# Pooled product of a token mixer written to two PSUM banks shared with its transposes, and its rows added in one later operation

## The chip, the cores and the metric

The kernel runs on one core of a Trainium2 chip. The metric is the device time of one execution in microseconds (us); the times shown are medians of several executions. TensorE is called PE in the profile, VectorE DVE, ScalarE ACT, GpSimd POOL, and the sync engine, which issues most transfers, SP.

## What is computed

One layer of an encoder with model width 1024: a pooling mixer, then a squared-ReLU MLP, each behind an RMS norm and added to the input, and a last RMS norm. It is applied to 2048 + 512 rows.

```python
def pool_mixer(h, w, scale):
    ...
    for g, win in enumerate(POOL_WINDOWS):          # 2, 4, 8, 16; 256 columns each
        ...
        mean = (jnp.take(csg, hi, axis=1) - jnp.take(csg, lo, axis=1)) / cnt
        outs.append(mean - hf[:, :, sl])
    d = jnp.stack(outs, axis=2).astype(h.dtype)
    y = jnp.einsum('bsgc,gce->bsge', d, w).reshape(B, S, D)
    return y * scale

x = x + pool_mixer(rms_norm(x, norm_mix_g[i]), pool_w, pool_scale)
a = jax.nn.relu(jnp.einsum('bsd,df->bsf', rms_norm(x, norm_mlp_g[i]), w_up))
x = x + jnp.einsum('bsf,fd->bsd', a * a, w_down)
return rms_norm(x, final_norm_g)
```

## The kernel before

The rows are worked through in five groups of 512 (`GROUPS`). Each group takes eight steps (`PAIRS`), so there are 40 steps; a step handles 512 of the 4096 hidden columns. Every float32 operand is split into a high part and a low remainder (for example `wu_hi`, `wu_lo`), and each product is made of three matmuls: high by high, high by low, low by high.

A step n of TensorE consists of four up tiles (`up_tile`, 24 matmuls each, into the two banks `up_ps`) and of the seven products of the step before (`product`, 12 matmuls each: P1, P5, P6, P3, P4, P7, P2 in that order), by which a 2 by 2 block product is formed with seven multiplications in place of eight. The products go to a ring of two pairs of PSUM banks (`ring_ps`, `ring_pair`). VectorE adds each pair to its accumulator (`evict`, line 832), and a product may start only when the pair it takes has been read, that is, when the eviction of the use before the last is done (semaphore `ring_read`). `ring_turns` lists which use of the ring is whose.

The mixer of group g + 1 runs inside group g. Its four windows w = 0 to 3 (256 columns each) are handled in the group's steps 3 to 6, one a step. In such a step TensorE first turns the window's normalized rows with eight transposes into the two banks `mix_ps` (`turn_window`, line 1198). ScalarE copies them out (`keep_turned`); later `turn_halos` puts four neighbour columns there. GpSimd makes the window sums, VectorE subtracts the own values (`subtract_own`, line 887), and ScalarE and VectorE split the result (`split_pooled`, lines 573 and 892) into `dt_hi` and `dt_lo`. After product P7 TensorE multiplies it with the pooling weights (`pool_out`, 24 matmuls of 256 columns at lines 1213 to 1215) in two halves, each of which takes a turn of the ring between P7 and P2. VectorE adds the halves to the rows `xr` (`add_pooled`, line 875).

The order of the work of each engine is written out by hand in `step` of that engine. The pieces that the prediction speaks of:

- On TensorE the end of a step is: P4, P7, `pool_out`, the up tile 4n + 3, P2; the next step begins with `turn_window` of the next window, then the up tile 4n + 4.
- On ScalarE the last up tile 4n + 3 is followed by relu (line 533), square (535), and the copy of the weights of tile 4n + 5 (`split_wu`, line 496).
- On VectorE the end of a step is: `split_wu(4n+4)` (line 756), eviction of P4, of P7, in the first group splits and sums of the down weights, `split_wu(4n+5)`, `sum_a(n, P5)` (line 809), eviction of P2, and the splits of the next step's products.

In the first group the down weights are also summed and split on ScalarE and VectorE and stored; from the second group on they are loaded ready-made from that store (`load_w`). At a group's boundary TensorE transposes the mixed rows (line 1239) into `mix_ps` as well.

Of the kernel before, what the change touches and what calls it, by code (L numbers as in the profile page):

```python
# [12 lines left out]
WINDOWS = 4  # L13
WC = D // WINDOWS
# [5 lines left out]
TT = GT // P  # L20
# [3 lines left out]
TURNS = CT + 1  # L24

FP = 4
PAIRS = F // (FP * P)
STEPS = GROUPS * PAIRS
# [10 lines left out]
P1, P5, P6, P3, P4, P7, P2 = range(7)  # L39
# [19 lines left out]
LAST = GROUPS - 1  # L59
# [7 lines left out]
WINDOW_STEP = 3  # L67
# [14 lines left out]
def ring_turns():  # L82

    turns, at = {}, 0
    for n in range(STEPS + 1):
        for k in range(NP if n > 0 else 0):
            turns[NP * (n - 1) + k] = at
            at += 1
            if k == P7 and n < STEPS and pooled_window(n) is not None:
                for half in range(2):  # L90
                    turns[(*pooled_window(n), half)] = at
                    at += 1
    return turns


def pooled_window(n):

    g, w = n // PAIRS, n % PAIRS - WINDOW_STEP
    return (g + 1, w) if g < LAST and 0 <= w < WINDOWS else None


TURN = ring_turns()


# [12 lines left out]
def build(nc, x, halos, w_up, w_down, pool_w, pool_scale, g_mix, g_mlp, g_fin, ends, bands, ident_in,  # L117
# [8 lines left out]
    with ctx:  # L126
# [6 lines left out]
        def sem(name):  # L133
            return ctx.enter_context(nc.semaphore(name))
# [24 lines left out]
        dt_hi = sb("dt_hi", [P, CT, GT], f32r)  # L159
# [95 lines left out]
        def ring_pair(r):  # L255
            return ring_ps[:, 2 * (r % 2):2 * (r % 2) + 2, :]
# [27 lines left out]
        ring_read = sem("ring_read")  # L284
        combined = sem("combined")
        p4_begun = sem("p4_begun")
        first_full = sem("first_full")
        first_read = sem("first_read")
        xr_in = [sem(f"xr_in{j}") for j in range(TT)]
# [67 lines left out]
        def _(sp):  # L357
# [41 lines left out]
                sp.dma_start(xh[:, :], halos[m]).then_inc(halo_in, 16)  # L399

            def load_pool_w(m, w):
                before = (m, w - 1) if w > 0 else (m - 1, WINDOWS - 1)
                if (*before, 1) in TURN:
                    sp.wait_ge(ring_full, TURN[(*before, 1)] + 1)
                sp.dma_start(pw_slot[:, :, :, :].rearrange("p s c e -> p (s c e)").bitcast(f32),
                             pw_cache[w]).then_inc(pw_slot_in, 16)

# [73 lines left out]
        def _(act):  # L481
# [91 lines left out]
                nc.scalar.copy(dt_hi[:, :, :], sums[w % 2][:, :, HALO:HALO + GT]).then_inc(dt_hi_done, 1)  # L573

            def mixed_stats(m):
                act.wait_ge(ring_read, TURN[(m, WINDOWS - 1, 1)] + 1)
                for j in range(TT):
                    if j > 0:
                        act.wait_ge(ms_m_done, TT * (m - 1) + j)
                    mean_square(xr[:, j, :], ms_m[:, j:j + 1]).then_inc(ms_m_done, 1)  # L580
# [170 lines left out]
        def _(dve):  # L751
# [47 lines left out]
            def sum_a(n, k):  # L799

                if not 0 <= n < STEPS:
                    return
                s = s_sum[:, :, :]
                before = {P5: NP * (n - 1) + P7, P6: NP * n + P5, P3: NP * n + P6, P7: NP * n + P3}[k]
                if before >= 0:
                    dve.wait_ge(a_lo_done, before + 1)
                if k == P5:
                    dve.wait_ge(sq_done, FP * (n + 1))
                    nc.vector.tensor_tensor(s, a_quad(n, 1, 0), a_quad(n, 1, 1), ALU.add).then_inc(s_done, 1)
                elif k == P6:  # L810
                    dve.wait_ge(s_done, 4 * n + 1)
                    nc.vector.tensor_tensor(s, s, a_quad(n, 0, 0), ALU.subtract).then_inc(s_done, 1)
                elif k == P3:
                    dve.wait_ge(s_done, 4 * n + 2)
                    nc.vector.tensor_tensor(s, a_quad(n, 0, 1), s, ALU.subtract).then_inc(s_done, 1)
                elif k == P7:
                    nc.vector.tensor_tensor(s, a_quad(n, 0, 0), a_quad(n, 1, 0), ALU.subtract).then_inc(s_done, 1)
# [49 lines left out]
                    nc.vector.tensor_tensor(p7, p7, p5, ALU.add).then_inc(combined, 1)  # L867

            def add_pooled(m, w):
                c = slice(w * WC, (w + 1) * WC)  # L870
                for half in range(2):
                    r = TURN[(m, w, half)]
                    rows = xr[:, 2 * half:2 * half + 2, c]
                    dve.wait_ge(ring_full, r + 1)
                    nc.vector.tensor_tensor(rows, ring_pair(r)[:, :, 0:WC], rows, ALU.add).then_inc(ring_read, 1)

            def first_add_pooled(w):
                c = slice(w * WC, (w + 1) * WC)
# [87 lines left out]
            def step(n):  # L966
                q0 = NP * (n - 1)
                g, s = n // PAIRS, n % PAIRS
                w = s - WINDOW_STEP
                windows = g < LAST and 0 <= w < WINDOWS  # L970
                split_wu(4 * n + 2)
                if n > 0:
                    evict(q0 + P1)
                    split_a(q0 + P6)
                    sum_a(n - 1, P3)
                    split_w(q0 + P3)
                    evict(q0 + P5)
                    split_a(q0 + P3)
                    sum_a(n - 1, P7)
                    split_w(q0 + P4)  # L980
                split_wu(4 * n + 3)
                if n > 0:
                    evict(q0 + P6)
                    split_a(q0 + P4)
                    split_w(q0 + P7)
                    evict(q0 + P3)
                    split_a(q0 + P7)
                    split_w(q0 + P2)
                if windows:
                    subtract_own(g + 1, w)  # L990
                    split_pooled(g + 1, w)
                split_wu(4 * n + 4)
                if n > 0:
                    evict(q0 + P4)
                    split_a(q0 + P2)
                    evict(q0 + P7)
                sum_w(n, P5)
                split_w(q0 + NP + P1)
                split_a(q0 + NP + P1)
                if windows:  # L1000
                    add_pooled(g + 1, w)
                split_w(q0 + NP + P5)
                sum_w(n, P7)
                sum_w(n, P6)
                split_wu(4 * n + 5)
                sum_a(n, P5)
                if n > 0:
                    evict(q0 + P2)
                split_a(q0 + NP + P5)
                if not is_boundary(n + 1):  # L1010
                    sum_a(n, P6)
                    split_w(q0 + NP + P6)
                    sum_w(n, P4)
# [147 lines left out]
        def _(pe):  # L1161
# [31 lines left out]
            def turn_window(m, w):  # L1193
                v = WINDOWS * (m - 1) + w
                pe.wait_ge(xw_done, NORMS * (v + 1))
                for c in range(CT):
                    for j in range(TT):
                        last = nc.tensor.transpose(mix_ps[:, c, j * P:(j + 1) * P],  # L1198
                                                   xw[:, j, c * P:(c + 1) * P], ident[:, :])
                    last.then_inc(x_turned, 1)  # L1200
# [8 lines left out]
            def pool_tile(j, dst, dt, pw, done):  # L1209
                r = slice(j * P, (j + 1) * P)  # L1210
                (hi, lo), (w_hi, w_lo) = dt, pw
                for c in range(CT):
                    nc.tensor.matmul(dst, hi[:, c, r], w_hi[:, c, :], start=(c == 0), stop=False)  # L1213
                    nc.tensor.matmul(dst, hi[:, c, r], w_lo[:, c, :], start=False, stop=False)  # L1214
                    last = nc.tensor.matmul(dst, lo[:, c, r], w_hi[:, c, :], start=False, stop=(c == CT - 1))  # L1215
                if done is not None:
                    last.then_inc(done, 1)

            def pool_out(m, w):
                v = WINDOWS * (m - 1) + w  # L1220
                pe.wait_ge(dt_lo_done, v + 1)
                pe.wait_ge(pw_slot_in, 16 * (v + 1))
                for half in range(2):
                    r = TURN[(m, w, half)]
                    pe.wait_ge(ring_read, r - 1)
                    for i in range(2):
                        pool_tile(2 * half + i, ring_pair(r)[:, i, 0:WC], (dt_hi, dt_lo),
                                  (pw_slot[:, 0, :, :], pw_slot[:, 1, :, :]), ring_full if i == 1 else None)

            def transpose(m, d):  # L1230
                if m is FIRST:
                    if d >= 6:
                        pe.wait_ge(h2_lo_done, d - 5)
                elif d < 2:
                    pe.wait_ge(ht_done, TURNS * WINDOWS * m)
                else:
                    pe.wait_ge(h2_lo_done, DT * m + d - 1)
                for j in range(TT):
                    last = nc.tensor.transpose(h2_bank(m, d)[:, j * P:(j + 1) * P],
                                               x1n[:, j, d * P:(d + 1) * P], ident[:, :])  # L1240
                last.then_inc(transposed, 1)
# [172 lines left out]
```

## Time and profile before

| | |
|---|---|
| median of 3 runs | 1790.6 us (1790.18 to 1791.56) |
| profiled execution | 1790.22 us |
| its span, first to last instruction | 1788.4 us |
| mean granted clock of TensorE | 0.996 |
| busy: TensorE, VectorE, ScalarE, GpSimd | 98%, 63%, 43%, 9% |

The profile is of one execution of its own; the span is shorter than its time by what lies around the program. A wait is put down to the event that came last. Matmuls are pipelined: one of 512 columns is shown with about 0.39 us, but one starts every 0.23 us, so stretches are measured here from start to start. The granted clock is a share of full speed; 1.00 is 2.4 GHz, the lower level of 1.2 GHz is 0.5, and a number between is a mean over a stretch with both.

### The profile page before, as it was taken

The page shows a single profiled execution, that of the slowest core. Times are in us where ns is not written, and L with a number is a line of the kernel's source. Part 1 is how long each engine was busy: PE and PEld are TensorE (multiplying, and loading weights), DVE is VectorE, ACT ScalarE, POOL GpSimd, SP SyncE. Part 2 cuts the span into 40 slices and gives each one's busy share as a digit, 9 for nine tenths or more (in the row PEclk, how much of TensorE's full clock was granted, in tenths as well). Part 3 has the DMA queues.
Part 4 walks back from the last instruction along what each step waited for, and adds up shares of the span by engine and source line. Part 5 has one row for each costly group of instructions (what it writes and reads, how often), then busy time and mean ns, then how long its engine had stood idle before and what let it go on. Part 6 is the DMA issues. An engine that isn't in the chain of part 4 may idle for free.

```text
span 1788.4 us, 20968 instructions
## 1 busy us (share of the span) xinstructions
PE 1756.3 (98%) x8156; PEld 1461.8 (82%) x8156; DVE 1122.7 (63%) x1178; ACT 761.4 (43%) x1186; POOL 158.7 (9%) x139
## 2 busy tenths in 40 slices
PE   8999999999999999999999999999999999999996
PEld 8888887778888888888888888888888888888885
DVE  6678888786555564765555647645556575445447
ACT  6556554554343335344333344343333543233232
POOL 4000112001001120010011200000112010000001
PEclk9999999999999999999999999999999999999998
DMA  7597766668856665668666555776665657666654
GB/s 266 218 348 281 265 252 242 245 263 326 307 212 224 223 224 212 247 242 295 243 223 223 213 212 204 280 295 223 224 224 212 235 205 273 240 223 239 233 202 163
DMA packets 80902, 432.67 MB, mean 242 GB/s; under 512 B 8860, under 2 KB 10780, under 8 KB 42916
## 3 DMA queue, kind: packets, MB, share of 16 engines
q1 hardware_dynamic: 57764, 347.44, 52.6%
q10 hardware_dynamic: 23040, 83.90, 13.8%
q8 instruction: 65, 1.06, 0.2%
q14 instruction: 33, 0.27, 0.0%
HBM read 360.00 MB, written 71.30 MB: 241 GB/s over the span
## 4 chain that ended last, share of the span: by engine, by line
PE 89%; DVE 6%; ACT 1%; DMA 1%; issue 1%; POOL 1%; ACTq 0%; SPq 0%; POOLq 0%; DVEq 0%
PE up_ps L1169 16%; PE up_ps L1171 16%; PE up_ps L1170 16%; PE ring_ps L1188 13%; PE ring_ps L1190 13%; PE ring_ps L1189 13%; DVE m_acc L832 1%; PE ring_ps L1213 1%; DVE w_slot L765 1%; PE ring_ps L1215 1%; PE ring_ps L1214 1%; DVE a_slot L773 1%; PE mix_ps L1198 1%; DVE wu_lo L756 1%; DMA wd_raw<-w_down 1%
## 5 line engine op out<-in xcount | busy, mean ns | idle before, releaser
L756 DVE TENSOR_TENSOR wu_lo<-wu_raw,wu_hi 128x1024 fp32r<-128x1024 f32 x158 | 195.8, 1239 | 579.7 <-ACT wu_hi L496 579.7
L1169 PE MATMUL up_ps<-h_hi,wu_hi 128*128 128x512 f32 x1280 | 501.4, 392 | 0.6 <-DVE h_lo L897 0.6
L1171 PE MATMUL up_ps<-h_hi,wu_lo 128*128 128x512 f32 x1280 | 498.5, 389 | 0.0
L1170 PE MATMUL up_ps<-h_lo,wu_hi 128*128 128x512 f32 x1280 | 498.5, 389 | 0.0
L533 ACT ACTIVATE a_raw<-up_ps 128x512 f32<-128x512 f32 x160 | 95.3, 596 | 509.0 <-PE up_ps L1171 509.0
L832 DVE TENSOR_TENSOR m_acc<-ring_ps,m_acc 128x1024 f32<-128x1024 f32 x245 | 298.6, 1219 | 18.8 <-PE ring_ps L1190 18.4
L1188 PE MATMUL ring_ps<-w_slot,a_slot 128*128 128x512 f32 x760 | 296.8, 391 | 1.1 <-DVE m_acc L832 1.1
L1190 PE MATMUL ring_ps<-w_slot,a_slot 128*128 128x512 f32 x760 | 295.9, 389 | 0.0
L1189 PE MATMUL ring_ps<-w_slot,a_slot 128*128 128x512 f32 x760 | 295.7, 389 | 0.0
L1171 PEld LDWEIGHTS up_ps<-h_hi,wu_lo 128*128 128x128 f32 x1280 | 240.2, 188 | 50.5
L1169 PEld LDWEIGHTS up_ps<-h_hi,wu_hi 128*128 128x128 f32 x1280 | 240.3, 188 | 49.4 <-DVE h_lo L897 1.2
L1170 PEld LDWEIGHTS up_ps<-h_lo,wu_hi 128*128 128x128 f32 x1280 | 240.4, 188 | 48.3
L525 ACT CAST a_slot<-s_sum 128x512 fp32r<-128x512 f32 x160 | 99.4, 621 | 278.4 <-PE ring_ps L1190 98.5
L1188 PEld LDWEIGHTS ring_ps<-w_slot,a_slot 128*128 128x128 f32 x760 | 142.6, 188 | 31.1 <-issue 1.5
L1190 PEld LDWEIGHTS ring_ps<-w_slot,a_slot 128*128 128x128 f32 x760 | 142.6, 188 | 29.9
L1189 PEld LDWEIGHTS ring_ps<-w_slot,a_slot 128*128 128x128 f32 x760 | 142.7, 188 | 29.2
L496 ACT CAST wu_hi<-wu_raw 128x1024 fp32r<-128x1024 f32 x160 | 165.4, 1034 | 0.0
L1188 PE MATMUL ring_ps<-w_more,a_slot 128*128 128x512 f32 x360 | 140.6, 391 | 0.1
L1190 PE MATMUL ring_ps<-w_more,a_slot 128*128 128x512 f32 x360 | 140.2, 389 | 0.0
L1189 PE MATMUL ring_ps<-w_more,a_slot 128*128 128x512 f32 x360 | 140.1, 389 | 0.0
L773 DVE TENSOR_TENSOR a_slot<-s_sum,a_slot 128x512 fp32r<-128x512 f32 x160 | 134.1, 838 | 3.4 <-ACT a_slot L525 3.4
L525 ACT CAST a_slot<-a_raw 128x512 fp32r<-128x512 f32 x120 | 74.5, 621 | 104.6 <-PE ring_ps L1190 104.5
(136 smaller groups left out, 1642.2 us busy)
## 6 DMA issues: line engine op xcount, KB each, us to landing
w_slot<-w_cache SPq DMA_DIRECT2D x134, 1024.0 KB, 5.1
w_more<-w_cache SPq DMA_DIRECT2D x90, 1024.0 KB, 5.1
wu_raw<-w_up ACTq DMA_DIRECT2D x160, 512.0 KB, 3.2
w_cache<-w_slot SPq DMA_DIRECT2D x56, 1024.0 KB, 4.9
wd_raw<-w_down SPq DMA_DIRECT2D x16, 1024.0 KB, 8.7
xr<-x SPq DMA_DIRECT2D x20, 512.0 KB, 7.6
out<-m_acc SPq DMA_DIRECT2D x20, 512.0 KB, 5.6
pw_slot<-pw_cache SPq DMA_DIRECT2D x16, 512.0 KB, 4.3
```

Of the source, the lines that this page charges most:

```text
L496: nc.scalar.copy(wu_hi[:, u % FT, :, :], wu_raw[:, u % FT, :, :]).then_inc(wu_hi_done, 1)
L525: nc.scalar.copy(a_slot[:, q % A_SLOTS, 0, :, :], a_source(q)).then_inc(a_hi_done, 1)
L533: nc.scalar.activation(a, up_ps[:, u % FT, :], ACT.Relu).then_inc(relu_done, 1)
L756: nc.vector.tensor_tensor(wu_lo[:, u % FT, :, :], wu_raw[:, u % FT, :, :], wu_hi[:, u % FT, :, :].bitcast(f32), ALU.subtract).then_inc(wu_ ...
L773: nc.vector.tensor_tensor(a_slot[:, i, 1, :, :], a_source(q), a_slot[:, i, 0, :, :].bitcast(f32), ALU.subtract).then_inc(a_lo_done, 1)
L832: nc.vector.tensor_tensor(dst, src, dst, ALU.add).then_inc(ring_read, 1)
L1169: nc.tensor.matmul(o, hi, h2_hi[:, d, :], start=(d == 0), stop=False)
L1170: nc.tensor.matmul(o, hi, h2_lo[:, d, :], start=False, stop=False)
L1171: last = nc.tensor.matmul(o, lo, h2_hi[:, d, :], start=False, stop=(d == DT - 1))
L1188: nc.tensor.matmul(dst, a_hi, hi, start=(k == 0), stop=False)
L1189: nc.tensor.matmul(dst, a_hi, lo, start=False, stop=False)
L1190: last = nc.tensor.matmul(dst, a_lo, hi, start=False, stop=(k == 1))
```

## The change

The pooled product is written into `mix_ps`, all four row tiles of 256 columns into the two banks, in place of two turns of the ring. One VectorE instruction over 4 x 256 columns adds them to `xr`, where two of 2 x 256 did. It stands behind `sum_a(n, P5)`, where the two stood behind the split of P1. Two new semaphores (`pool_full`, `pool_read`) take the place of the ring's in `load_pool_w`, `mixed_stats`, `add_pooled` and `pool_out`, and `turn_window` waits for `pool_read` for every window but the first of a group.

```diff
@@ ring_turns
-            if k == P7 and n < STEPS and pooled_window(n) is not None:
-                for half in range(2):
-                    turns[(*pooled_window(n), half)] = at
-                    at += 1
     return turns
-
-
-def pooled_window(n):
-
-    g, w = n // PAIRS, n % PAIRS - WINDOW_STEP
-    return (g + 1, w) if g < LAST and 0 <= w < WINDOWS else None
...
             def load_pool_w(m, w):
-                before = (m, w - 1) if w > 0 else (m - 1, WINDOWS - 1)
-                if (*before, 1) in TURN:
-                    sp.wait_ge(ring_full, TURN[(*before, 1)] + 1)
+                if WINDOWS * (m - 1) + w > 0:
+                    sp.wait_ge(pool_full, WINDOWS * (m - 1) + w)
...
             def mixed_stats(m):
-                act.wait_ge(ring_read, TURN[(m, WINDOWS - 1, 1)] + 1)
+                act.wait_ge(pool_read, WINDOWS * m)
...
             def add_pooled(m, w):
-                c = slice(w * WC, (w + 1) * WC)
-                for half in range(2):
-                    r = TURN[(m, w, half)]
-                    rows = xr[:, 2 * half:2 * half + 2, c]
-                    dve.wait_ge(ring_full, r + 1)
-                    nc.vector.tensor_tensor(rows, ring_pair(r)[:, :, 0:WC], rows, ALU.add).then_inc(ring_read, 1)
+                rows = xr[:, :, w * WC:(w + 1) * WC]
+                dve.wait_ge(pool_full, WINDOWS * (m - 1) + w + 1)
+                nc.vector.tensor_tensor(rows, mix_ps[:, :, :].rearrange("p b (i c) -> p (b i) c", c=WC), rows,
+                                        ALU.add).then_inc(pool_read, 1)
...
                 split_a(q0 + NP + P1)
-                if windows:
-                    add_pooled(g + 1, w)
                 split_w(q0 + NP + P5)
                 sum_w(n, P7)
                 sum_w(n, P6)
                 split_wu(4 * n + 5)
                 sum_a(n, P5)
+                if windows:
+                    add_pooled(g + 1, w)
                 if n > 0:
                     evict(q0 + P2)
...
             def turn_window(m, w):
                 v = WINDOWS * (m - 1) + w
                 pe.wait_ge(xw_done, NORMS * (v + 1))
+                if w > 0:
+                    pe.wait_ge(pool_read, v)
...
-                for half in range(2):
-                    r = TURN[(m, w, half)]
-                    pe.wait_ge(ring_read, r - 1)
-                    for i in range(2):
-                        pool_tile(2 * half + i, ring_pair(r)[:, i, 0:WC], (dt_hi, dt_lo),
-                                  (pw_slot[:, 0, :, :], pw_slot[:, 1, :, :]), ring_full if i == 1 else None)
+                for j in range(TT):
+                    pool_tile(j, mix_ps[:, j // 2, j % 2 * WC:(j % 2 + 1) * WC], (dt_hi, dt_lo),
+                              (pw_slot[:, 0, :, :], pw_slot[:, 1, :, :]), pool_full if j == TT - 1 else None)
...
                 elif d < 2:
-                    pe.wait_ge(ht_done, TURNS * WINDOWS * m)
+                    pe.wait_ge(pool_read, WINDOWS * m)
```

How the instructions move is seen at three places. The line numbers of the changed kernel are about ten lower than those before. First VectorE at the end of a windowed step of the second group, before (line 756 is `split_wu`, 832 an eviction, 773 a split of activations, 809 `sum_a`, 875 `add_pooled`):

```order
L756 TENSOR_TENSOR wu_lo<-wu_raw,wu_hi 128x1024 [waits wu_hi_done]
L832 TENSOR_TENSOR m_acc<-ring_ps,m_acc 128x1024 [waits ring_full]
L773 TENSOR_TENSOR a_slot<-a_raw,a_slot 128x512 [waits a_hi_done]
L832 TENSOR_TENSOR m_acc<-ring_ps,m_acc 128x1024 [waits ring_full]
L773 TENSOR_TENSOR a_slot<-a_raw,a_slot 128x512 [waits a_hi_done]
L875 TENSOR_TENSOR xr<-ring_ps,xr 128x2x256 [waits ring_full] x2
L756 TENSOR_TENSOR wu_lo<-wu_raw,wu_hi 128x1024 [waits wu_hi_done]
L809 TENSOR_TENSOR s_sum<-a_raw 128x512 [waits sq_done,a_lo_done]
L832 TENSOR_TENSOR m_acc<-ring_ps,m_acc 128x1024 [waits ring_full]
L773 TENSOR_TENSOR a_slot<-s_sum,a_slot 128x512 [waits a_hi_done]
```

and in the changed kernel:

```order
L747 TENSOR_TENSOR wu_lo<-wu_raw,wu_hi 128x1024 [waits wu_hi_done]
L823 TENSOR_TENSOR m_acc<-ring_ps,m_acc 128x1024 [waits ring_full]
L764 TENSOR_TENSOR a_slot<-a_raw,a_slot 128x512 [waits a_hi_done]
L823 TENSOR_TENSOR m_acc<-ring_ps,m_acc 128x1024 [waits ring_full]
L764 TENSOR_TENSOR a_slot<-a_raw,a_slot 128x512 [waits a_hi_done]
L747 TENSOR_TENSOR wu_lo<-wu_raw,wu_hi 128x1024 [waits wu_hi_done]
L800 TENSOR_TENSOR s_sum<-a_raw 128x512 [waits sq_done,a_lo_done]
L863 TENSOR_TENSOR xr<-mix_ps,xr 128x4x256 [waits pool_full]
L823 TENSOR_TENSOR m_acc<-ring_ps,m_acc 128x1024 [waits ring_full]
L764 TENSOR_TENSOR a_slot<-s_sum,a_slot 128x512 [waits a_hi_done]
```

The add is one row now and stands behind the second weight split and the sum, ahead of the eviction of P2. Second, TensorE from the end of product P2 of that step into the next step, before (line 1198 is `turn_window`, 1169 the first matmul of an up tile):

```order
L1188 MATMUL ring_ps<-w_slot,a_slot 128x512
L1189 MATMUL ring_ps<-w_slot,a_slot 128x512
L1190 MATMUL ring_ps<-w_slot,a_slot 128x512
L1198 MATMUL mix_ps<-ident,xw 128x128 [waits xw_done]
L1198 MATMUL mix_ps<-ident,xw 128x128 x7
L1169 MATMUL up_ps<-h_hi,wu_hi 128x512 [waits relu_done,wu_lo_done]
```

and in the changed kernel:

```order
L1177 MATMUL ring_ps<-w_slot,a_slot 128x512
L1178 MATMUL ring_ps<-w_slot,a_slot 128x512
L1179 MATMUL ring_ps<-w_slot,a_slot 128x512
L1189 MATMUL mix_ps<-ident,xw 128x128 [waits pool_read,xw_done]
L1189 MATMUL mix_ps<-ident,xw 128x128 x7
L1158 MATMUL up_ps<-h_hi,wu_hi 128x512 [waits relu_done,wu_lo_done]
```

No instruction has moved there; the first transpose waits for `pool_read` as well. Third, TensorE at the beginning of `pool_out`, before:

```order
L1189 MATMUL ring_ps<-w_more,a_slot 128x512
L1190 MATMUL ring_ps<-w_more,a_slot 128x512
L1213 MATMUL ring_ps<-pw_slot,dt_hi 128x256 [waits ring_read,pw_slot_in,dt_lo_done]
L1214 MATMUL ring_ps<-pw_slot,dt_hi 128x256
L1215 MATMUL ring_ps<-pw_slot,dt_lo 128x256
```

and in the changed kernel:

```order
L1178 MATMUL ring_ps<-w_more,a_slot 128x512
L1179 MATMUL ring_ps<-w_more,a_slot 128x512
L1204 MATMUL mix_ps<-pw_slot,dt_hi 128x256 [waits pw_slot_in,dt_lo_done]
L1205 MATMUL mix_ps<-pw_slot,dt_hi 128x256
L1206 MATMUL mix_ps<-pw_slot,dt_lo 128x256
```

The wait for the ring is gone from its first row (and from the 13th, where the second half began); the waits for the weights and for `dt_lo` are left.

## Rows read from the trace of the kernel before

**Rows 1.** The page, part 1: busy time, share of the span, instructions of each engine.

```profile
PE 1756.3 (98%) x8156; PEld 1461.8 (82%) x8156; DVE 1122.7 (63%) x1178; ACT 761.4 (43%) x1186; POOL 158.7 (9%) x139
```

**Rows 2.** Waits of TensorE: total us, times, longest; the two largest.

```profile
PE ring_ps L1213 <- DVE m_acc L832: 5.7, 2, 4.0
PE mix_ps L1239 <- DVE h_lo L897: 4.4, 5, 1.9
```

**Rows 3.** Timeline of TensorE, group one, windows 2 and 3: start, duration, [idle before].

```profile
271.21 0.36 PE L1213 MATMUL ring_ps<-pw_slot,dt_hi 128*128 128x256 f32 x1 [1.74 <-DVE m_acc L832]
...
274.38 0.40 PE L1169 MATMUL up_ps<-h_hi,wu_hi 128*128 128x512 f32 x1
...
320.49 0.52 PE L1213 MATMUL ring_ps<-pw_slot,dt_hi 128*128 128x256 f32 x1 [3.96 <-DVE m_acc L832]
...
324.95 0.40 PE L1169 MATMUL up_ps<-h_hi,wu_hi 128*128 128x512 f32 x1
```

**Rows 4.** Timeline of VectorE in the same two windows.

```profile
266.61 1.23 DVE L892 TENSOR_TENSOR dt_lo<-sums,dt_hi 128x1024 fp32r<-128x1024 f32 x1 [1.12 <-ACT dt_hi L573]
...
282.30 1.23 DVE L756 TENSOR_TENSOR wu_lo<-wu_raw,wu_hi 128x1024 fp32r<-128x1024 f32 x1 [1.83 <-ACT wu_hi L496]
...
315.89 1.23 DVE L892 TENSOR_TENSOR dt_lo<-sums,dt_hi 128x1024 fp32r<-128x1024 f32 x1 [1.11 <-ACT dt_hi L573]
...
319.13 1.22 DVE L832 TENSOR_TENSOR m_acc<-ring_ps,m_acc 128x1024 f32<-128x1024 f32 x1
```

**Rows 5.** Stretches: us, TensorE busy (instructions), granted clock, transfers' share, GB/s.

```profile
316.40:320.40 4.00, 0.14 (x1) 1.00 0.96 344
320.50:324.80 4.30, 4.30 (x23) 0.60 0.96 402
379.70:382.00 2.30, 2.30 (x14) 1.00 0.00 0
```

**Rows 6.** Timeline of TensorE in group two, window 1.

```profile
585.19 0.28 PE L1213 MATMUL ring_ps<-pw_slot,dt_hi 128*128 128x256 f32 x1
...
586.51 0.29 PE L1215 MATMUL ring_ps<-pw_slot,dt_lo 128*128 128x256 f32 x1
...
588.21 0.40 PE L1169 MATMUL up_ps<-h_hi,wu_hi 128*128 128x512 f32 x1
...
593.69 0.39 PE L1188 MATMUL ring_ps<-w_slot,a_slot 128*128 128x512 f32 x1
...
596.42 1.03 PE L1198 MATMUL mix_ps<-ident,xw 128*128 128x128 f32 x8
```

**Rows 7.** Timeline of ScalarE in that window.

```profile
593.89 0.60 ACT L533 ACTIVATE a_raw<-up_ps 128x512 f32<-128x512 f32 x1 [5.82 <-PE up_ps L1171]
...
595.06 1.03 ACT L496 CAST wu_hi<-wu_raw 128x1024 fp32r<-128x1024 f32 x1
```

**Rows 8.** Timeline of VectorE in that window.

```profile
596.12 1.23 DVE L756 TENSOR_TENSOR wu_lo<-wu_raw,wu_hi 128x1024 fp32r<-128x1024 f32 x1 [7.03 <-ACT wu_hi L496]
597.27 0.69 DVE L809 TENSOR_TENSOR s_sum<-a_raw 128x512 f32<-128x512 f32 x1
597.87 1.22 DVE L832 TENSOR_TENSOR m_acc<-ring_ps,m_acc 128x1024 f32<-128x1024 f32 x1
```

**Rows 9.** The page, part 5: evictions with accumulation (busy, mean ns, idle before).

```profile
L832 DVE TENSOR_TENSOR m_acc<-ring_ps,m_acc 128x1024 f32<-128x1024 f32 x245 | 298.6, 1219 | 18.8 <-PE ring_ps L1190 18.4
```

**Rows 10.** Line 875 by itself: ns min/median/max, first and last start.

```profile
L875 DVE TENSOR_TENSOR xr<-ring_ps,xr x32: 679/684/692, 183.2 to 1373.5; 128x512 f32<-128x512 f32 x32
```

**Rows 11.** Timelines of TensorE and VectorE in group four, end of window 2.

```profile
1336.50 1.03 PE L1198 MATMUL mix_ps<-ident,xw 128*128 128x128 f32 x8
...
1337.95 1.22 DVE L832 TENSOR_TENSOR m_acc<-ring_ps,m_acc 128x1024 f32<-128x1024 f32 x1
```

**Rows 12.** Timeline of TensorE at the first boundary.

```profile
379.65 1.32 PE L1239 MATMUL mix_ps<-ident,x1n 128*128 128x128 f32 x8 [1.94 <-DVE h_lo L897]
```

More of the change, by code:

```diff
@@ L286, in build @@
         p4_begun = sem("p4_begun")
+        pool_full = sem("pool_full")
+        pool_read = sem("pool_read")
         first_full = sem("first_full")
```

## The prediction

> **What bounds the kernel now.** I read the page first, then TensorE's waits, then the timelines of TensorE, VectorE and ScalarE in the steps that carry a mixer window. TensorE is busy for 98% of the span [rows 1], so the rest of the program counts only where TensorE waits for it. The list of its waits is short [rows 2]: 5.7 us before the first product of `pool_out` (line 1213), in two waits, both ended by VectorE's accumulation at line 832, and 4.4 us at group boundaries, which the change does not touch. So what the change can win lies in `pool_out`, and what it can lose is any new wait of TensorE, since TensorE has no slack to repay one.
>
> The timelines show the two waits [rows 3]: 1.74 us in window 2 and 3.96 us in window 3 of the first group, where VectorE also splits the down weights and is late. What ended the second was the eviction of P4, started at 319.13 for 1.22 us [rows 4]: it ended at 320.35 and TensorE started at 320.49, so a release costs 0.14 us. After that wait the mean granted clock was 0.60 over `pool_out`, so mostly at the lower of its two levels (1.2 and 2.4 GHz), against 1.00 during it [rows 5], and the 24 matmuls took 324.95 - 320.49 = 4.46 us. In a later group the same 24 matmuls take 588.21 - 585.19 = 3.02 us [rows 6]; the first 11 intervals take 586.51 - 585.19 = 1.32 us, 0.12 each, so without a stop in the middle 24 would take 2.88 us. The 0.14 us between is the second half's wait for the ring.
>
> **What the change removes.** Pooled tiles no longer take ring turns, so both ring waits of `pool_out` go; its data wait, for `dt_lo`, stays. Window 2 of the first group: `dt_lo` was written by 266.61 + 1.23 = 267.84 [rows 4], long before TensorE came, so all 1.74 us go, and 274.38 - 271.21 - 2.88 = 0.29 us in the product itself: 2.03 us. Window 3: `dt_lo` ends at 315.89 + 1.23 = 317.12, releasing TensorE at 317.26. TensorE went idle at 320.49 - 3.96 = 316.53, so 0.73 us of wait remains, now on `dt_lo`, and 3.23 go. The clock should then hold, which gives 4.46 - 2.88 = 1.58 more: 4.81 us. The other 14 windows give the 0.14 us of the second half each (slightly low for the first two): 1.96 us. Removed: 2.03 + 4.81 + 1.96 = 8.8 us. What is late next in that place is the P4 eviction for product P2, but P2 follows a whole up tile of about 5.5 us (593.69 - 588.21 [rows 6]), so it is done by then.
>
> **What it adds.** The mix banks now have three users in turn: the transposes of `turn_window`, the halos, and the pooled tiles. So `turn_window` of the next window (line 1198) waits until `add_pooled` has read the banks. That add has also moved: behind `split_wu(4n+5)` and `sum_a(n, P5)` on VectorE, as the order rows of the change show. VectorE works in order, so the chain to TensorE is: the step's last up tile ends; ScalarE applies relu and square and copies the next weights; VectorE subtracts them, makes the sum, makes the add; TensorE may turn. TensorE has only product P2 to do meanwhile.
>
> In a later group [rows 6, 7, 8]: P2 starts at 593.69 and the next `turn_window` at 596.42, so the cover is 2.73 us. Relu starts at 593.89, the copy at 595.06, the subtraction at 596.12, the sum at 597.27, and the slot behind the sum, where the P2 eviction stands now, opens at 597.87. The add takes that slot. For its length the nearest row is line 832 with 1.22 us: as many elements, out of PSUM and added to SBUF [rows 9]. Two of today's half-size adds at 0.684 us make 1.37 us [rows 10], which is the other end; I take 1.22, since one instruction of 1,024 elements is what is issued. So 597.87 + 1.22 + 0.14 = 599.23, against 596.42: **2.81 us of wait per window**, 2.96 at the other end. The chain's links stand at the same distances in every window: the last such one gives 1337.95 + 1.22 + 0.14 - 1336.50 = 2.81 [rows 11]. The first group is no exception, as there too VectorE stands idle, 1.83 us in window 2, before line 756 of that place [rows 4].
>
> How often: the wait is there for w > 0, so in windows 1, 2 and 3 of four groups, 12 times. After window 3 comes a step without `turn_window`, and nothing on TensorE asks for the banks until the boundary. 12 x 2.81 = **33.7 us** (35.5 at the other end).
>
> Small edits. One add in place of two takes 0.15 us less of VectorE; VectorE idles 7.03 us in the same step of a later group [rows 8], so it is worth nothing, and if that idle were gone it would be worth 16 x 0.15 = 2.4 us at most. The eviction of P2 and the split of P5 come 1.2 us later; they are needed by the next step's second product, which stands behind a turn, an up tile of about 5.5 us and a product of 2.73 us, and without that cover they would cost 1.2 us a window. The weight load of the pool on the sync queue waits for the same event under another name, and the queue's order is unchanged: nothing. ScalarE's statistics wait for the last add, in a later step: nothing.
>
> **Sum.** The profiled execution took 1790.22 us (span 1788.4 and 1.8 around it), 0.4 below the median of the runs, 1790.6. 1790.2 - 8.8 + 33.7 = **1815.1 us**, so 1815.
>
> **The clock.** After the idle of 3.96 us the mean clock of the next 4.3 us was 0.60 [rows 5]. After one of 1.94 us at a boundary [rows 12] it was 1.00 in the next 2.3 us [rows 5]. The new wait of 2.81 us lies between; I take it as held, because it is closer to the gap that held, and its cost if not is rival A. The Trainium skill, page "TensorE: Matmul & The Clock Gate", section "Why this matters for your kernels", warns against idle gaps between bursts of matmuls because the array then falls back to the slow clock. [...]
>
> **Rivals.** A: the clock falls after the new waits. One fall cost 1.58 us above; 12 make 19.0, so 1834 us, and a few of them lie between. For it: the 3.96 us row. Against it: the 1.94 us row.
>
> B: the stalls of the first group come back elsewhere, because VectorE is as late as before and only the place of the wait moves (to product P2, or to `dt_lo` in every window). Then 8.8 us are not won: 1824 us. Against it: P2's cover of 5.5 us, and `dt_lo` at 267.84 in window 2.
>
> C, the other side: the add gets ahead of the chain. What decides is when it ends. If it ended within 2.73 - 0.14 = 2.59 us of P2's start, TensorE would not wait, and the time would be 1790.2 - 8.8 = 1781.4 us; break-even is a wait of 8.8 / 12 = 0.73 us, or an add that ends 2.1 us sooner than I worked out. For it: VectorE idles 7.03 us just before [rows 8] and the pooled tiles are complete by 588.2, so there was room for an early add. Against it: the order of VectorE's instructions puts the add after the subtraction that ends this idle time, and an engine that runs in order cannot pull it forward.
>
> D: the change doesn't do what it says, because TensorE makes up for the wait. It has 4.4 us of boundary waits [rows 2] that could shrink; even all of them leave 1810.7 us.
>
> **How the numbers follow.** Forecast 0.70, A 0.18, B 0.05, D 0.02, C 0.03, and 0.02 for a mix near no change. A difference under 0.2%, 3.6 us, cannot be told from none. The range goes from 1809, a little under D, to 1834, the whole of A, and takes in B and the dearer add (1817). Slower 0.95, same 0.02, faster 0.03.
>
> **What would show it.** Right: the waits of TensorE list the turning transposes behind the add, 12 times, about 2.8 us each; line 1213's wait shrinks to under 1 us in one window; the add takes 1.22 us. Wrong: no such wait or one under 1 us; granted clock below 1.00 after it (A); new idle time before product P2 in the first group (B).

## The result and the profile after

The changed kernel takes 1820.8 us (median of five, 1818.2 to 1825.1) against 1790.6: a ratio of 1.0171, interval 1.0155 to 1.0187. The forecast was slower, 1815, in a range of 1809 to 1834. The profiled execution took 1818.15 us, with a span of 1816.3.

The page's first line and TensorE's waits of the changed kernel (total us, times, longest), to be read beside [rows 1, 2]:

```profile
PE 1758.3 (97%) x8156; PEld 1461.4 (80%) x8156; DVE 1120.4 (62%) x1162; ACT 762.9 (42%) x1186; POOL 158.9 (9%) x139
```

```profile
PE mix_ps L1189 <- DVE xr L863: 32.0, 12, 2.7
PE mix_ps L1227 <- DVE h_lo L886: 3.8, 5, 1.8
...
PE mix_ps L1204 <- DVE dt_lo L881: 0.6, 1, 0.6
```

TensorE is busy for 2 us more in a span that is 28 us longer: it stands idle. The wait on the evictions (5.7 us in rows 2) is gone, and 0.6 us on `dt_lo` is left of it. In its place stands the wait of the turning transposes (line 1189, 1198 before) for the new add (line 863), 12 times.

One of the 12, in group two, window 1, TensorE first (line 1204 begins `pool_out`, 1158 the up tile, 1177 product P2):

```profile
588.46 0.28 PE L1204 MATMUL mix_ps<-pw_slot,dt_hi 128*128 128x256 f32 x1
...
591.33 0.39 PE L1158 MATMUL up_ps<-h_hi,wu_hi 128*128 128x512 f32 x1
...
596.82 0.39 PE L1177 MATMUL ring_ps<-w_slot,a_slot 128*128 128x512 f32 x1
...
602.36 1.07 PE L1189 MATMUL mix_ps<-ident,xw 128*128 128x128 f32 x8 [2.66 <-DVE xr L863]
```

then VectorE in the same place:

```profile
599.25 1.23 DVE L747 TENSOR_TENSOR wu_lo<-wu_raw,wu_hi 128x1024 fp32r<-128x1024 f32 x1 [8.77 <-ACT wu_hi L487]
600.39 0.68 DVE L800 TENSOR_TENSOR s_sum<-a_raw 128x512 f32<-128x512 f32 x1
601.00 1.22 DVE L863 TENSOR_TENSOR xr<-mix_ps,xr 128x1024 f32<-128x1024 f32 x1
```

P2 starts at 596.82, and with its 2.73 us the transposes could start at 599.55; they start at 602.36, 2.81 us later, as worked out. The add ends at 602.22, 0.14 us before. VectorE idled 8.77 us ahead of this chain, with the pooled tiles complete from 591.3 on. `pool_out` takes 591.33 - 588.46 = 2.87 us, against 3.02 [rows 6].

In the first group, window 2 has no wait left ahead of `pool_out`. Window 3, TensorE, to be read beside [rows 3]:

```profile
323.02 0.38 PE L1204 MATMUL mix_ps<-pw_slot,dt_hi 128*128 128x256 f32 x1 [0.65 <-DVE dt_lo L881]
...
325.97 0.40 PE L1158 MATMUL up_ps<-h_hi,wu_hi 128*128 128x512 f32 x1
```

Its wait is 0.65 us where it was 3.96, and the product takes 2.95 us where it took 4.46: the clock held.

The clock after the new waits, changed kernel, three stretches after the start of the transposes (us, TensorE busy, granted clock, transfers' share, GB/s):

```profile
602.80:606.00 3.20, 3.20 (x18) 1.00 0.30 128
...
1266.30:1269.50 3.20, 3.20 (x14) 0.60 0.35 146
1315.60:1318.80 3.20, 3.20 (x14) 0.60 0.35 148
```

After 10 of the 12 waits of this execution the clock held; after two of them, equal in length, it fell. What a fall costs is read from the start of the transposes to the first product behind the next up tile (line 1177), here where the clock held and where it fell:

```profile
608.76 0.39 PE L1177 MATMUL ring_ps<-w_slot,a_slot 128*128 128x512 f32 x1
...
1265.91 1.06 PE L1189 MATMUL mix_ps<-ident,xw 128*128 128x128 f32 x8 [2.66 <-DVE xr L863]
...
1273.90 0.39 PE L1177 MATMUL ring_ps<-w_slot,a_slot 128*128 128x512 f32 x1
```

The stretch takes 608.76 - 602.36 = 6.40 us with the clock held, 6.39 in the mean, and 1273.90 - 1265.91 = 7.99 us where it fell; behind the other fall it takes 7.79. So the two falls cost 1.60 and 1.40 us. With the predicted sum that closes this execution: 1815.1 + 3.0 = 1818.1, measured 1818.15; that it closes to a tenth is partly chance, since smaller terms (the first two windows, the boundaries) came out some tenths off.

### The profile page after: what moved, and what is told of

Its sections match the earlier page's. It is cut to its first block, busy times and chain, and to the rows that moved or that the text cites. A ratio compares the mean times of both kernels' runs of the same rounds, so it can differ in the third digit from the quotient of the medians.

```text
span 1816.3 us, 20964 instructions
## 1 busy us (share of the span) xinstructions
PE 1758.3 (97%) x8156; PEld 1461.4 (80%) x8156; DVE 1120.4 (62%) x1162; ACT 762.9 (42%) x1186; POOL 158.9 (9%) x139
## 3 DMA queue, kind: packets, MB, share of 16 engines
q10 hardware_dynamic: 23040, 83.90, 13.6%
## 4 chain that ended last, share of the span: by engine, by line
PE 85%; DVE 8%; ACT 2%; issue 2%; DMA 2%; POOL 1%; ACTq 0%; SPq 0%; POOLq 0%; DVEq 0%
PE up_ps L1158 15%; PE up_ps L1159 15%; PE up_ps L1160 15%; PE ring_ps L1177 12%; PE ring_ps L1179 12%; PE ring_ps L1178 12%; DMA wd_raw<-w_down 1%; DVE m_acc L823 1%; DVE w_slot L756 1%; ACT wu_hi L487 1%; PE mix_ps L1189 1%; DVE a_slot L764 1%; DVE xr L863 1%; DVE wu_lo L747 1%; PE mix_ps L1206 1%
## 5 line engine op out<-in xcount | busy, mean ns | idle before, releaser
L823 DVE TENSOR_TENSOR m_acc<-ring_ps,m_acc 128x1024 f32<-128x1024 f32 x245 | 298.7, 1219 | 18.7 <-PE ring_ps L1179 18.4
```

What stands on the lines that cost most here:

```text
L823: nc.vector.tensor_tensor(dst, src, dst, ALU.add).then_inc(ring_read, 1)
```

## The experiments

The theory: the change loses by where the add stands (the last link of a chain that only P2 covers), and wins by leaving the ring. The main rival: sharing the mix banks costs by itself. Beside them, the clock: are the 5.7 us by which the median exceeds 1815 falls after some of the waits? Each experiment is compared with runs of the kernel before on its own chip, whose median was 1790.6 or 1790.7.

**The add where the two adds stood before.** The whole change, with only this moved back:

```diff
                 split_a(q0 + NP + P1)
+                if windows:
+                    add_pooled(g + 1, w)
                 split_w(q0 + NP + P5)
...
                 sum_a(n, P5)
-                if windows:
-                    add_pooled(g + 1, w)
```

> The whole change, but with the one add at the place where the two adds stood before, behind the split of P1. Theory (the wait comes from the place of the add, behind the weight split, and not from the shared banks): no wait of the turning transposes, the 8.8 us of the ring waits are won, 1781.4 us, 1779 to 1785. Rival (sharing the mix banks costs by itself, wherever the add stands): the waits of 2.7 us stay, 1810 to 1820. Rival B (the first group's relief comes back elsewhere): no turning wait but 1789 to 1791.

Measured: 1780.9 us (1780.4 to 1782.1), a ratio of 0.9946 (0.9932 to 0.9960): faster than the kernel before by 9.7 us. The largest waits of TensorE in it:

```profile
PE mix_ps L1227 <- DVE h_lo L886: 3.8, 5, 1.7
PE ring_ps L1235 <- DMA ident<-ident_in: 2.8, 1, 2.8
PE ring_ps L1177 <- DVE m_acc L823: 1.1, 1, 1.1
PE mix_ps L1204 <- DVE dt_lo L881: 0.6, 1, 0.6
```

No turning wait is left though the banks are shared as in the change. VectorE does the add in its idle time:

```profile
579.96 1.22 DVE L863 TENSOR_TENSOR xr<-mix_ps,xr 128x1024 f32<-128x1024 f32 x1 [1.05 <-PE mix_ps L1206]
587.68 1.23 DVE L747 TENSOR_TENSOR wu_lo<-wu_raw,wu_hi 128x1024 fp32r<-128x1024 f32 x1 [6.49 <-ACT wu_hi L487]
```

So sharing the banks costs nothing, the first group's relief stays (rival B falls), and the late place is the loss: 1820.8 - 1780.9 = 39.9 us.

**The ring as before, the adds late.** The other half alone: the kernel before, with its two adds moved behind `sum_a(n, P5)`.

```diff
-                if windows:
-                    add_pooled(g + 1, w)
                 split_w(q0 + NP + P5)
...
                 sum_a(n, P5)
+                if windows:
+                    add_pooled(g + 1, w)
```

> The kernel before, with only its two adds moved behind the sum of the activations; the ring and its turns stay. Theory (place): product P2 needs the first half's ring pair, so it waits until 4.18 + 0.68 + 0.14 us after it could start, 5.0 us with nothing beside it, in all 16 windows: 80 us, and if the clock falls each time 16 x 1.6 more, 1870 to 1896 us. Rival (the place is harmless, the banks are what costs): 1790 us, no new wait.

Measured: 1906.2 us (one run), 10 us above the range that was expected. Its two largest waits of TensorE:

```profile
PE ring_ps L1188 <- DVE xr L875: 77.4, 16, 4.8
PE ring_ps L1213 <- DVE m_acc L832: 5.7, 2, 4.0
```

and two stretches, before and after the end of one of these waits:

```profile
581.20:586.10 4.90, 0.16 (x1) 1.00 0.30 107
586.20:589.80 3.60, 3.60 (x9) 0.54 0.00 0
```

The late place costs with the ring too, and more, since nothing covers it: 16 waits, each of which puts P2 off by 5.0 us. The clock fell after every one; in this place P2 takes 4.41 us in place of 2.73. If every fall cost as much, 1790.6 + 80 + 16 x 1.68 = 1897.5, still 9 us short. The falls were dearer than that: the 44 matmuls from P2's first one on take 1.4 to 3.0 us longer than the same ones before, 32.2 us over the 16 waits in place of 26.9. Another 2.7 us lie before the first window, and the last 1 us stays open.

**The add one place earlier**, ahead of the sum:

```diff
                 split_wu(4 * n + 5)
-                sum_a(n, P5)
                 if windows:
                     add_pooled(g + 1, w)
+                sum_a(n, P5)
```

> The change with the add one place earlier, between the weight split and the sum of the activations. Theory: every wait is shorter by the 0.60 us that the sum holds VectorE: 2.2 us, 12 times, 26.4 us, so 1807.8 us, and up to three falls of the clock more, 1807 to 1813. Rival (the wait is a fixed price of passing the banks from VectorE to TensorE): 2.7 us as in the change, 1816 to 1825.

Measured: 1813.6 us (1812.3 to 1817.8). The wait follows the place, and is not a fixed price:

```profile
PE mix_ps L1189 <- DVE xr L863: 24.9, 12, 2.2
```

That is 7.1 us less than in the change, for 12 x 0.60 = 7.2 expected. The median lies 0.6 us above the theory's range, and the clock is why: shorter waits are followed by falls as well. In the profiled execution three of the 12 were, for 1.6 us each: 1807.8 + 4.8 = 1812.6, measured 1812.3. Two stretches after equal waits of 2.06 us:

```profile
908.00:911.00 3.00, 3.00 (x16) 1.00 0.44 180
955.00:958.00 3.00, 3.00 (x11) 0.50 0.49 205
```

**The wait filled with matmuls.** Ten matmuls of 512 columns, whose result the next up tile overwrites, ahead of the transposes (this adds work and changes no result):

```diff
+FILL = 10
...
                 if w > 0:
+                    n = PAIRS * (m - 1) + WINDOW_STEP + w
+                    pe.wait_ge(wu_lo_done, 4 * n + 1)
+                    pe.wait_ge(relu_done, 4 * n - FT + 1)
+                    for _ in range(FILL):
+                        nc.tensor.matmul(up_ps[:, 0, :], wu_hi[:, 0, 0, :], h2_hi[:, 0, :], start=True, stop=True)
                     pe.wait_ge(pool_read, v)
```

> The change with ten more matmuls of 512 columns, whose results are overwritten, in each of the 12 waits ahead of the transposes: TensorE works through some 2.3 us of the wait. Theory (what the change takes over 1815 us is the clock that falls after some of the waits): the wait's length stays, the clock no longer falls, 1815 us in every run, spread under 1.5 us. Rival (the rest is something else, for example later transfers): 1818 to 1825 with the same spread as the change.

Measured: 1815.1 us (1814.3 to 1815.4): ten more matmuls in each of 12 places make the change 5.7 us faster. The turning wait that is left, and the clock after two of the places:

```profile
PE mix_ps L1195 <- DVE xr L864: 3.6, 12, 0.3
```

```profile
1266.80:1269.80 3.00, 3.00 (x18) 1.00 0.41 172
1314.50:1317.50 3.00, 3.00 (x18) 1.00 0.42 172
```

The chain is as long as before, and the time is the predicted one with the clock held: after all 12 waits the stretch to the end of the up tile takes 6.4 us. The same execution has an idle gap that was left empty, at the first boundary, and there the clock fell:

```profile
PE mix_ps L1233 <- DVE h_lo L887: 4.0, 5, 2.5
```

```profile
383.00:386.00 3.00, 3.00 (x8) 0.50 0.55 224
```

So what the change takes over 1815, and its spread from run to run, is the clock: (1818.2 - 1815.1) / 1.6 to (1825.1 - 1815.1) / 1.6, some two to six falls in an execution. That count is worked out, not traced, for the runs that were not profiled, but each run's mean granted clock bears it out: in the five runs of the change it goes down from 0.995 to 0.991 as the time goes up from 1818.2 to 1825.1, and in the four filled runs it is 0.996.

**The turning transposes one up tile later.** The late add stays; TensorE gets more to do before it needs the banks:

```diff
-                if windows:
-                    turn_window(g + 1, w)
                 up_tile(4 * n)
+                if windows:
+                    turn_window(g + 1, w)
...
-                if windows:
-                    keep_turned(g + 1, w)
                 activate(4 * n)
                 split_wu(4 * n + 2)
+                if windows:
+                    keep_turned(g + 1, w)
```

> The change with the add where the change has it, but with the turning transposes one up tile later on TensorE (and ScalarE's copies of them behind the relu and weight copy of that tile). Theory (the wait is only what product P2 does not cover): the cover grows from 2.7 to 8.2 us, the add is done at 5.5, so there is no turning wait and the time is that of the early add, 1781 us, at most 1784 if the later copies delay the first group. Rival (the late add costs VectorE or the banks, whatever TensorE does in between): 1810 to 1820.

Measured: 1780.8 us (1779.9 to 1781.8), ratio 0.9946 (0.9932 to 0.9959), and the waits of TensorE have no turning transposes:

```profile
PE mix_ps L1227 <- DVE h_lo L886: 4.0, 5, 1.8
PE ring_ps L1235 <- DMA ident<-ident_in: 2.6, 1, 2.6
PE ring_ps L1177 <- DVE m_acc L823: 1.1, 1, 1.1
```

The add's late place costs VectorE nothing. It costs only where TensorE comes for the banks too early.

**The add one place later**, behind the eviction of P2:

```diff
                 sum_a(n, P5)
-                if windows:
-                    add_pooled(g + 1, w)
                 if n > 0:
                     evict(q0 + P2)
+                if windows:
+                    add_pooled(g + 1, w)
```

> The change with the add one place later, behind the eviction of P2. Theory: each wait is longer by one place of 1.13 us, 3.9 us, 12 times, 47.3 us, so 1828.7 us with the clock held; the clock falls after more of the waits than in the change, 1.6 us each, all 12 give 1848. I expect 1835 to 1848. Rival (the wait has a fixed price): 1816 to 1825.

Measured: 1848.8 us (1848.4 to 1852.5), 0.8 above the range that was expected.

```profile
PE mix_ps L1189 <- DVE xr L863: 45.7, 12, 4.0
```

The wait grows by 13.7 us for 12 x 1.13 = 13.6. From the transposes' start to the end of the up tile TensorE took longer than 6.39 us after 10 of the 12 waits, by 18.4 us in sum: 1828.7 + 18.4 = 1847.1, against the 1848.4 of the profiled run. The remaining 1.3 us were not traced; the clock was low once more at the first boundary (0.50 from 390 to 393 us).

**Two adds for the one, in the filled wait.**

```diff
-                rows = xr[:, :, w * WC:(w + 1) * WC]
                 dve.wait_ge(pool_full, WINDOWS * (m - 1) + w + 1)
-                nc.vector.tensor_tensor(rows, mix_ps[:, :, :].rearrange("p b (i c) -> p (b i) c", c=WC), rows,
-                                        ALU.add).then_inc(pool_read, 1)
+                for b in range(2):
+                    rows = xr[:, 2 * b:2 * b + 2, w * WC:(w + 1) * WC]
+                    nc.vector.tensor_tensor(rows, mix_ps[:, b, :].rearrange("p (i c) -> p i c", c=WC), rows,
+                                            ALU.add).then_inc(pool_read, 1)
...
```

The fill stands in it as above, and every count that is waited for on `pool_read` is doubled.

> The filled wait of the run before with two adds of half the width in place of the one, at the same late place (the fill keeps the clock, so that small differences show). Theory: the add is one link of the chain, so two of 0.684 us in place of one of 1.22 us make every wait 0.15 us longer, 1.8 us in all, 1816.9 us. Rival (a second add starts before the first is done, start to start 0.60 us, and nothing or less is lost): 1815 to 1816.

Measured: 1816.0 us (1815.7 to 1816.6), 0.9 above the filled wait with one add. Its turning wait:

```profile
PE mix_ps L1196 <- DVE xr L865: 4.5, 12, 0.5
```

and the two adds of one window, merged into one row:

```profile
601.46 1.28 DVE L865 TENSOR_TENSOR xr<-mix_ps,xr 128x512 f32<-128x512 f32 x2
```

0.9 us in 12 waits is 0.075 each, half of what I expected: the pair takes 1.28 us and not 2 x 0.684 = 1.37, so the second add starts 0.60 us after the first, before the first's 0.684 us are over. The medians are of two chips; that the turning waits differ by 0.9 us in sum too (4.5 against 3.6) says the same within one trace each. One add is the better form, by so little that it shows only where the clock is held.

## Why the prediction was right

**The new wait.** Right in mechanism, place, number and size: 12 waits of line 1189 behind line 863, each 2.81 us by starts (2.66 by the list, which counts from the end of the pipelined matmul). Its price per window came from rows before that already held each link of the chain at its distance; the add took 1.22 us, as its nearest row did. That the place is the cause is shown from two sides: the add earlier, or the transposes later, and the whole wait is gone.

**What was removed.** 8.8 us were worked out; the early add is 9.7 us faster than before. The remaining wait in window 3, 0.73 predicted, was 0.65 us. The first two windows of the first group gave 0.22 and 0.29 us and not the 0.14 that I took for them, which the prediction had noted as low; the rest of the 0.9 us is within the spread of the runs.

**The clock.** This is the term that was mis-sized. I took the clock as held, "because it is closer to the gap that held", and kept its fall as rival A with all 12 waits. It falls after some, anew in each execution: two in the profiled one, worth 3.0 us, some two to six over the runs, 5.7 us in the median. The step that failed was to read one row as a bound. One boundary gap of 1.94 us had held the clock; in the runs here it fell after waits of 2.06 us, and, in the kernel with the early add, after 1.74 us at the first boundary. The stretch behind that gap and its transposes, kernel with the early add:

```profile
382.50:385.50 3.00, 3.00 (x8) 0.50 0.07 25
```

The Trainium skill, page "TensorE: Matmul & The Clock Gate", section "Why this matters for your kernels", advises against idle gaps between bursts of matmuls, but it names gaps longer than these waits, so for 2.81 us its rule gives a held clock and not rival A. Here the measurement decides: the clock fell after waits of 2.06 and 2.66 us as well, and putting matmuls into the gap won 5.7 us.

**The rivals.** B fell with the early add; C was right in its condition (the add done within 2.59 us of P2's start costs nothing and gives 1781.4) and the early add shows it at 1780.9, but the change doesn't put it there. D fell: the boundary waits shrank by 0.6 us only (4.4 to 3.8).

The Trainium skill's first page, "Trainium Kernel Development and Optimization", section "Best Practices", says that consistent bubbles can mean that SBUF or PSUM ran out. Twelve equal bubbles on shared PSUM banks look like that. The trace agrees that the banks were what TensorE waited for, but two runs with the same banks have no bubble: the banks sufficed, they were only given back late.

## What to carry to other kernels

A buffer with several users in turn is held until its last reader is done, so on an engine that runs in order the reader's place is part of the buffer's price: work out the start of the slot it gets from the rows of the instructions around it, and compare it with when the next user comes. Here the same sharing is worth -10 us or +30 us by a few places in VectorE's list. And the price of a stall on TensorE is its length plus, now and then, about 1.6 us of slow clock behind it, which also makes the time spread from run to run.

## What the runs showed of the hardware

The granted clock after an idle gap is not a function of the gap's length alone: after equal gaps in one execution it held or fell. In the profiled executions it fell after three of 12 waits of 2.06 us, two of 12 of 2.66 us, ten of 12 of 3.8 us and all 16 of 4.84 us. A fall cost 1.4 to 1.6 us behind the shorter waits, up to 2.5 us behind those of 3.8 us and up to 3.0 us behind those of 4.84 us. Ten dummy matmuls in each gap kept the clock at 1.00 in the stretches read, left none of the 12 waits with a slow stretch behind it, and cut the spread of the runs from 6.9 to 1.2 us. A wait of TensorE on VectorE ended 0.14 us after VectorE's instruction in the kernel before and after alike.
